# A streaming-encoder layer: weight units cast from the input at every use, without a bf16 scratch

**Trace summary.** How to read it: one execution, slowest core, us unless ns; L and a number is a source line. 1 busy time by engine, 2 the same in 40 slices (tenths; PEclk the granted TensorE clock), 3 DMA queues, 4 the chain that set the end, 5 groups by cost and what they waited for, 6 DMA issues and landing times.

```text
span 2401.2 us, 32616 instructions; the slowest of 8 cores (2394.0 to 2401.2 us)
## 1 busy us (share of the span) xinstructions
PE 2345.2 (98%) x11104; PEld 1043.3 (43%) x11104; DVE 974.4 (41%) x1542; ACT 875.8 (36%) x1276; POOL 106.6 (4%) x202
## 2 busy tenths in 40 slices
PE   5999999999999999999999999999999999999997
PEld 2444344444444444444444444444444444444443
DVE  2244444533345333453434524345243452424532
ACT  2222535622246222462225622355223552225421
POOL 1000000000000000000000000000000000000000
PEclk9999999999999999999999999999999999999999
DMA  9999798699998999958896576755766445453443
GB/s 181 158 182 188 130 160 136 121 189 190 182 181 155 200 210 196 188 129 214 218 186 166 129 225 188 176 148 154 214 195 173 126 159 168 157 176 108 143 149 122
DMA packets 61615, 406.37 MB, mean 169 GB/s; under 512 B 7184, under 2 KB 7312, under 8 KB 27280
## 3 DMA queue, kind: packets, MB, share of 16 engines
q0 software_dynamic: 28624, 180.99, 46.2%
q1 hardware_dynamic: 32832, 223.30, 27.6%
HBM read 527.56 MB, written 57.67 MB: 244 GB/s over the span
## 4 chain that ended last, share of the span: by engine, by line
PE 89%; DMA 5%; DVE 2%; ACT 2%; issue 1%; DVEq 0%; POOL 0%; SPq 0%; ACTq 0%; POOLq 0%
PE ps L313 24%; PE ps L321 24%; PE ps L342 24%; PE ps L492 4%; PE ps L464 3%; PE ps L377 2%; DMA wr<-wgu 2%; PE ps L451 2%; PE ps L414 2%; DMA wr<-wd 2%; PE ps L400 1%; DMA scratch<-wr 1%; PE ps L270 1%; ACT rr L607 1%; ACT rr L610 1%
## 5 line engine op out<-in xcount | busy, mean ns | idle before, releaser
L313 PE MATMUL ps<-hT,wr 128*128 128x512 bf16 x2800 | 663.4, 380 | 7.9 <-DMA wr<-wgu 6.1
L321 PE MATMUL ps<-hT,wr 128*128 128x512 bf16 x2800 | 662.3, 379 | 0.0
L342 PE MATMUL ps<-hid,wr 128*128 128x512 bf16 x2816 | 639.6, 379 | 3.2 <-DMA wr<-wd 3.1
L722 DVE TENSOR_TENSOR hid<-sg,ps 128x512 bf16<-128x512 f32 x352 | 242.0, 688 | 846.9 <-PE ps L321 774.7
L559 ACT ACTIVATE sg<-ps 128x512 f32<-128x512 f32 x352 | 210.1, 597 | 859.0 <-PE ps L313 858.7
L313 PEld LDWEIGHTS ps<-hT,wr 128*128 128x128 bf16 x2800 | 273.8, 98 | 346.4 <-issue 22.1
L321 PEld LDWEIGHTS ps<-hT,wr 128*128 128x128 bf16 x2800 | 274.1, 98 | 331.2 <-issue 3.3
L342 PEld LDWEIGHTS ps<-hid,wr 128*128 128x128 bf16 x2816 | 273.2, 98 | 320.5 <-issue 12.5
L541 ACT ACTIVATE nsq<-xt 128x512 f32<-128x512 f32 x224 | 140.6, 628 | 285.8 <-DVE xt L781 235.2
L628 ACT ACTIVATE PT<-ps,gd 128x1024 bf16<-128x1024 f32 (+3 forms) x156 | 167.5, 1079 | 120.2 <-DVE ps L861 119.9
L781 DVE SCALAR_TENSOR_TENSOR xt<-ps,xt 128x512 f32<-128x512 f32 x128 | 88.5, 691 | 238.2 <-PE ps L342 237.2
(11 more groups left out here) (74 smaller groups left out, 1005.6 us busy)
## 6 DMA issues: line engine op xcount, KB each, us to landing
wr<-wgu POOLq DMA_DIRECT2D x99, 1024.0 KB, 13.5
wr<-scratch SPq DMA_DIRECT2D x99, 1024.0 KB, 5.4
wr<-wd POOLq DMA_DIRECT2D x69, 704.0 KB, 8.7
wr<-scratch SPq DMA_DIRECT2D x59, 704.0 KB, 4.1
scratch<-wr SPq DMA_DIRECT2D x28, 1024.0 KB, 10.2
wr<-win POOLq DMA_DIRECT2D x18, 1024.0 KB, 14.3
xt<-x SPq DMA_DIRECT2D x7, 2048.0 KB, 17.5
y<-xt SPq DMA_DIRECT2D x7, 2048.0 KB, 15.0
```

Source lines behind the costliest of these rows:

```text
L313: ins = e.matmul(bank(j % 2), lhsT=w[:, 0, c, lo:lo + 128], rhs=h[:, c, :], start=(c == 0), stop=(c == NDC - 1))
L321: ins = e.matmul(bank(2 + j % 2), lhsT=w[:, 1, c, lo:lo + 128], rhs=h[:, c, :], start=(c == 0), stop=(c == NDC - 1))
L342: ins = e.matmul(bank(dc % 2), lhsT=w[:, fc, :], rhs=hid[:, fc, :], start=(fc == 0), stop=(fc == NFC - 1))
L722: e.tensor_tensor(out=hid[:, j, :], in0=sg[:, j % 2, :], in1=bank(2 + j % 2), op=ALU.mult).then_inc(v_hid, 1)
```

**Old kernel.**

| | before |
|---|---|
| time, median of 3 runs | 2404.25 us (2402.36 to 2557.19) |
| the profiled execution: its time, its span | 2402.7 us, 2401.2 us |
| TensorE busy | 2345.2 us (98%) |
| VectorE, ScalarE, GpSimd busy | 974.4, 875.8, 106.6 us |
| GpSimd's DMA queue (casts) | 180.99 MB, 46.2% of 16 engines' span |
| SyncE's DMA queue | 223.30 MB, 27.6% |
| HBM read, written | 527.56 MB, 57.67 MB |

**Reference program.**

```python
x = x + 0.5 * (silu(rms(x) @ w_gate1) * (rms(x) @ w_up1)) @ w_down1    # 1024 -> 2816 -> 1024
proj = rms(x) @ w_in                                                  # 1024 -> q, k, v, u of 512 each
a = attention(rms(q), rms(k), v)      # chunks of 64, own and 8 previous ones, 8 heads, relative bias
p = pool(u)                           # trailing means of 2, 4, 8, 16 frames less the frame, a linear map, a scale
x = x + concat(a, p) @ w_out
x = x + 0.5 * (silu(rms(x) @ w_gate2) * (rms(x) @ w_up2)) @ w_down2
x = rms(x)
```

**Modification.** The scratch, the copies into it and the loads from it are gone. The GpSimd queue loads every unit, at every use, from the float32 input with a cast. One semaphore for each slot is left. The SyncE queue only loads x and constants and stores y, and three of its x loads and y stores are placed by a count of TensorE's work, or by their stage, instead of by their place among the weight loads.

```diff
@@ -24,7 +24,6 @@
 N_REL = 257
 
 
-UNIT = {"g1": (0, 11), "d1": (11, 8), "in": (19, 4), "out": (23, 2), "g2": (25, 11), "d2": (36, 8)}
 COLS = {"g1": 4096, "d1": 2816, "in": 4096, "out": 4096, "g2": 4096, "d2": 2816}
 
 
@@ -84,7 +83,6 @@
     bias_h = dt("biasT", [128, 8 * 320], F32, kind="ExternalInput").ap()
     rows_h = dt("rows", [128, 136 + 8 * N_REL], F32, kind="ExternalInput").ap()
     y_h = dt("y", [NT, 128, NDC * T], F32, kind="ExternalOutput").ap()
-    sc_h = dt("scratch", [44, 128, 4096], BF16, kind="Internal").ap()
 
 
     plan = stages(NT)
@@ -127,21 +125,7 @@
         h_before[nm] = last.get(h_slot[nm])
         last[h_slot[nm]] = nm
 
-    uses, cast, copied, copy_of = {}, [], [], {}
-    copies_in_slot = [0] * NR
-    copy_count = {}
-    for n, u in enumerate(units):
-        k = uses.get(u, 0)
-        uses[u] = k + 1
-        at = {"g1": 2 + u[1] % 5, "d1": 2 + u[1] % 5, "g2": 1 + u[1] % 6, "d2": 1 + u[1] % 6}.get(u[0], 2 + u[1])
-        cast.append(k <= at)
-        copied.append(k == at)
-        if k == at:
-            copies_in_slot[n % NR] += 1
-            copy_of[u] = (n % NR, 16 * copies_in_slot[n % NR])
-        copy_count[n] = copies_in_slot[n % NR]
-
-    landed = {n: 16 * sum(cast[m] == cast[n] for m in range(n % NR, n + 1, NR)) for n in range(len(units))}
+    landed = {n: 16 * (n // NR + 1) for n in range(len(units))}
 
     def a_units(i):
         return 16 if i == 0 else 20
@@ -208,8 +192,6 @@
         s_prm, s_c, s_c16 = sem("prm"), sem("const"), sem("const16")
         s_w0 = sem("w0_first")
         s_w = [sem(f"w{s}") for s in range(NR)]
-        s_wc = [sem(f"wc{s}") for s in range(NR)]
-        s_cp = [sem(f"cp{s}") for s in range(NR)]
         s_x0 = [sem(f"x0_{c}") for c in range(4)]
         s_x = [sem(f"x{b}") for b in range(3)]
         s_y = [sem(f"y{b}") for b in range(3)]
@@ -238,7 +220,7 @@
             return wr[:, n % NR, 0:cols]
 
         def w_sem(n):
-            return (s_wc if cast[n] else s_w)[n % NR]
+            return s_w[n % NR]
 
         def freed(n):
 
@@ -928,21 +910,19 @@
 
         def gpsimd_program(e):
 
-            for half, x_part, landing in ((0, 1, s_w0), (1, 3, s_wc[0])):
+            for half, x_part, landing in ((0, 1, s_w0), (1, 3, s_w[0])):
                 e.wait_ge(s_x0[x_part], 16)
                 c0 = half * NDC // 2
                 e.dma_start(out=wslot(0, 4096).rearrange("p (m c f) -> p m c f", m=2, c=NDC)[:, :, c0:c0 + NDC // 2],
                             in_=w_h["g1"][0].rearrange("p (m c f) -> p m c f", m=2, c=NDC)[:, :, c0:c0 + NDC // 2]
                             ).then_inc(landing, 16)
             for n, (kind, k) in enumerate(units):
-                if n == 0 or not cast[n]:
+                if n == 0:
                     continue
                 if n >= NR:
                     done, val = freed(n - NR)
                     e.wait_ge(done, val)
-                    if copy_count[n - NR] > 0:
-                        e.wait_ge(s_cp[n % NR], 16 * copy_count[n - NR])
-                e.dma_start(out=wslot(n, COLS[kind]), in_=w_h[kind][k]).then_inc(s_wc[n % NR], 16)
+                e.dma_start(out=wslot(n, COLS[kind]), in_=w_h[kind][k]).then_inc(s_w[n % NR], 16)
                 if n == NR:
                     e.memset(V[:, :, :, 1, :], 1.0).then_inc(g_set, 1)
                     e.dma_start(out=bdiag[:], in_=cb_h[:, :]).then_inc(s_c16, 16)
@@ -973,32 +953,15 @@
                     e.dma_start(out=invc[:].rearrange("p g t -> p (g t)"), in_=invc_h[:, :]).then_inc(s_c, 16)
                 if st_["kind"] == "GU" and st_["f"] == 2 and st_["t"] == 0:
                     e.wait_ge(v_guard, 4)
+                    e.wait_ge(p_out, 1)
                     load_x(2)
                 if st_["kind"] == "W" and 0 < st_["t"] < NT - 1:
                     store_y(st_["t"] - 1)
-                n1 = first_unit[s_ + 1] if s_ + 1 < len(plan) else len(units)
-                for n in range(first_unit[s_], n1):
-                    kind, k = units[n]
-                    if st_["kind"] == "D" and st_["f"] == 1 and st_["t"] >= 2 and k == 3 and st_["t"] + 1 < NT:
-                        load_x(st_["t"] + 1)
-                    if st_["kind"] == "D" and st_["t"] == NT - 1 and st_["f"] == 2 and k == 3:
-                        store_y(NT - 2)
-                    if not cast[n]:
-                        done, val = freed(n - NR)
-                        e.wait_ge(done, val)
-                        if copy_count[n - NR] > 0:
-                            e.wait_ge(s_cp[n % NR], 16 * copy_count[n - NR])
-                        cs, cv = copy_of[units[n]]
-                        e.wait_ge(s_cp[cs], cv)
-                        e.dma_start(out=wslot(n, COLS[kind]), in_=sc_h[UNIT[kind][0] + k][:, 0:COLS[kind]]
-                                    ).then_inc(s_w[n % NR], 16)
-
-                    m = n - 3
-                    if m >= 0 and copied[m]:
-                        kind, k = units[m]
-                        e.wait_ge(w_sem(m), landed[m])
-                        e.dma_start(out=sc_h[UNIT[kind][0] + k][:, 0:COLS[kind]], in_=wslot(m, COLS[kind])
-                                    ).then_inc(s_cp[m % NR], 16)
+                if st_["kind"] == "D" and st_["f"] == 1 and 2 <= st_["t"] < NT - 1:
+                    e.wait_ge(p_down, 8 * d_no[s_] + 1)
+                    load_x(st_["t"] + 1)
+                if st_["kind"] == "D" and st_["t"] == NT - 1 and st_["f"] == 2:
+                    store_y(NT - 2)
             t = NT - 1
             for c in range(0, NDC, 2):
                 e.wait_ge(v_h, 8 * norm_no[("NF", t)] + c + 2)
```

**Predicted.** The prediction took TensorE to bound the kernel, with casting fitting beside it. It summed 2404 - 5 (waits at copies removed) + 3 (later tiles) = 2402 us, 8 times in 10 between 2392 and 2425 us, within 2% at 0.93.

**Effect.** About level: a run takes 0.29% less time than it did.

The kernel after the change takes 2396.4 us (median of 11 runs, 2395.27 to 2481.51) against 2404.25 us before (median of 11 runs as well, 2401.75 to 2871.95): a ratio of 0.9971, 95% interval 0.9962 to 0.9980. That is 7 us (5 to 9 us) less.

A forecast was written before the change was run, and what follows sets the result against it.

The forecast's parts named there:

- TensorE bounds the kernel: From 660 us, where the change acts, TensorE is busy for 298.81 of 300 us; from 60 us, nearly all cast, 296.18.
- The price of casting: From 60 to 400 us, casting took 6.05 us per MB; with x and y, 261 us within a tile of about 293.
- Removed: Copies to scratch go, and with them waits between 400 and 960 us where casts and copies meet: 3.1 and 1.8 us.
- Added: 0 to 3 us in each of six later tiles, likeliest about 3 us in all, mostly held off by five prefetch slots.
- The sum behind it: Gate/up, output projection, down: 118 us of DMA, 131 with both x and y, against about 128 us of matmuls.
- The other side: Casts beside x and y stall some 10 us in each of six tiles, plus late ring refills: 2470 us; chance 0.06.

**Why the prediction was right, and which of its sizes were off.**

**The main cause.** The kernel is 7 us (0.29%; 5 to 9 us) faster because the copies of units into the HBM scratch are gone. In one run of stages at 525 to 660 us, gate/up and output projection and down of the third tile, they cost 2.9 to 6.3 us on every core (132.4 to 135.8 us before, 129.5 after on all cores), and behind it up to 0.8 us on three cores. There the first copies met a DMA queue that was still casting every unit. With only the first ten of the 44 copies put back into a kernel that casts everything, the time was that of before (2404.42 us, ratio 0.9997, 0.9985 to 1.0008). What hurt was the copies' traffic with HBM, not the slots that they held: with the slots held about as long (the casting queue waited 62 us for them, and 71 us before) but nearly no bytes moved, and every unit cast, the time was 2398.61 us (ratio to before 0.9969, 0.9957 to 0.9982), and with the bytes of all 44 copies written to HBM and no slot held it was 14 us over that of before (ratio 1.0058, 1.0040 to 1.0077). DMAs of 0.91 of these bytes into a tile in SBUF cost nothing (2397.94 and 2398.25 us, and 129.5 us in those stages); with their destination alone put back to HBM these stages took 132.0 to 137.0 us.

**TensorE bounds the kernel, and full casting keeps up with it.** The prediction read this from 60 to 360 us, where the kernel before already cast everything and made no copy yet (the first came at 467.8 us). Right: after, TensorE is busy for 298.8 of 300 us in each stretch of 300 us from 360 to 2160 us on core 7, with the DMA engines at a share of 0.85 to 0.88.

**The price of casting**, 6.05 us of DMA per MB written, read from 60 to 400 us, so 261 us of DMA with x and y in a tile of 293 us. Right in size: over the whole kernel 327.34 MB took 81.4% of 2393.7 us, 5.95 us per MB.

**Removed: 5 us of waits on weights at 400 to 960 us.** The prediction put these down to casts that meet copies. The place and the cause were right and the size nearly so: the stages at 525 to 660 us lost 6.3 us on the slowest core. The waits (3.1 and 1.8 us) understate it: 710 matmuls ran from 500 to 660 us before and 739 run after, and 29 matmuls at 0.216 us are 6.3 us.

**Added: 0 to 3 us in each later tile, likeliest about 3 in all.** This is the term that was mis-sized: it measured 0. After, gate/up, output projection and down took 129.5 us on every core in each of the six later tiles, and from about 950 us on, the way from one gate/up to the next took on every core, with every unit cast, what it had taken before with more and more bf16 loads, within 0.1 us. The sum behind it set DMA time against TensorE time in this tightest run of stages, 131 against 128 us, and feared that full engines mean late casts. They don't here. With 0.91 of the copies' bytes sent to a tile in SBUF the engines were full (a share of 1.00 from 500 to 660 us, the second queue 16.2%), and these stages still took 129.5 us on every core.

**The sum.** 2404 - 5 + 3 = 2402 us was forecast, and 2396.4 measured. Of the 5.6 us between, 3 are the added term. The removed one was short by 1.3, if the profiled execution stands for the others. Between the two profiled executions another 1.5 us lay in the first 71 us, where both programs do the same work and single cores vary by 4 to 6 us. I don't ascribe it to the change.

**The other side, 2470 us**, took the loss at 360 to 660 us as a sign of casts beside x and y transfers. That reading was wrong: x and y are still moved there, and TensorE lost nothing once the copies were gone.

**What stays open** is why the HBM end matters. From 500 to 660 us I estimate the HBM traffic of a core as twice the casts' bytes (float32 in), plus x and y, plus the copies: 2 x 23.12 + 4.19 = 50.4 MB after, 315 GB/s; 2 x 21.41 + 8.78 = 51.6 MB, 323 GB/s, with the copies' bytes written to HBM and no slot held. To keep pace with after, that kernel needed 2 x 23.12 + 8.78 = 55.0 MB, 344 GB/s, and did not get it. With DMAs of 0.91 of the bytes that read HBM and write SBUF it was 2 x 22.19 + 8.39 = 52.8 MB, 330 GB/s, and the loss was small (a median of 130.6 us in these stages). These figures would fit a ceiling on HBM traffic of a little over 320 GB/s for a core with all eight running, lower when more of it is writes; that is argued and not shown (no run changed the number of cores or the mix alone).
The Trainium skill, page "HBM Reference", section "Specifications (TRN2)", says that the two cores of an HBM domain share its bandwidth, about 358 GB/s each. The rates above lie below that figure, and no run here separates the cores of a pair.

**What to carry to other kernels.**

A cache of converted data in HBM is paid for when it is filled. Where the casts it saves would have been hidden anyway, as they are here once the copies are gone, only the bill is left. Look at the stretch in which the old and the new traffic overlap, not at the mean share of a queue: after the change the casting queue works at 81% and nothing behind the first 66 us waits for it, and before it worked at 46% over the span and something did. A queue that is seen waiting need not delay anybody (62 us on held slots cost TensorE nothing), and the chain of work that ended last, which ran through these copies before, does not tell whether the hold or the bytes made it long; hold the slots without the bytes, and move the bytes without the hold, before you name one of them.

**What the runs showed of the hardware that was not expected.**

**A DMA share of 1.00 is not a shortage.** With the copies replaced by DMAs of 0.91 of their bytes into SBUF, these and the casts filled the engines from 500 to 660 us, and the casts kept their pace (23.19 MB in 160 us, 23.12 without any copy). With the same DMAs into HBM, at a share of 1.02, the casts landed 21.41 MB. A share is time and not bytes: a MB of casts took 5.8 us of it in the first case (83.8% of 160 us for 23.19 MB) and 6.5 us in the second (86.9% for 21.41 MB). The Trainium skill, page "DMA: Bandwidth & Descriptors", section "Issuing engines are not separate DMA queues", says that transfers run on the same 16 engines whichever engine issues them; the traces fit that, and do not test it: all weights on one queue lost nothing against two (gate/up, output projection and down took 129.5 us in every later tile after, and before too, but for 130.1 us in one tile on one core).

**The spread between cores is made in the first 70 us.** After, the fastest and the slowest core end at 2389.8 and 2393.7 us, 3.9 us apart; the 12th gate activation of their first gate/up began at 65.4 and 69.2 us, 3.8 us apart. Both cores, 40 to 60 us, the slowest (core 5) first, then the fastest (core 6); TensorE's busy time stands behind the length, its granted clock third from the end:

```profile
40.00:60.00 20.00, 17.04 (x72) 7.22 (x70) 2.75 (x4) 2.98 (x5) 1.06 (x2) 0.91 1.01 192
```

```profile
40.00:60.00 20.00, 19.34 (x89) 8.51 (x89) 3.44 (x5) 3.58 (x6) 1.06 (x2) 1.00 1.03 194
```

In the first 60 us the slowest core waited once for 3.0 us on a gate/up unit, and its granted clock fell to a mean of 0.91 over these 20 us (at the lower of the two levels, 1.2 GHz, for a part of them: 0.57 from 48 to 52 us, right behind the wait); the other waited for 0.6 us in two pieces, and its clock stayed at 1.00.
